# Down products of the experts as three rounded products, with the down weights split once per expert

## The diff under test

The hidden rows and the down weights are each written as a rounded high part and the rest, both float32r, and the down product becomes high times high, high times low and low times high. The weights of an expert are split at its start: ScalarE casts them in two pieces of 1024 columns and VectorE subtracts, on both engines ahead of the gate and up pieces of the next expert. The hidden rows are split once per block, with a further subtraction on VectorE at the end of its work for the block. The down weights of the expert after the next are loaded as soon as the raw ones are split. The diff also clears some semaphores in an earlier phase and orders their allocation anew.

```diff
@@ experts: tiles
-        hT = sb("hiddenT", [P, F // P, P])
+        d_high, d_low = sb("down_high", [P, 2 * WD], F32R), sb("down_low", [P, 2 * WD], F32R)
+        hT_high, hT_low = sb("hidden_highT", [P, F // P, P], F32R), sb("hidden_lowT", [P, F // P, P], F32R)
...
+        DOWN_PIECES = 2
+        down_piece = lambda u, n: slice(u * WD + n * D, u * WD + (n + 1) * D)
@@ sync
-            def next_d(e, u, first):
-
-                held(sp, downed, first * 2 + 2 * SH, g.passed)
-                load_d(1 - u, of(g.w_down, e))
+            def next_d(e, u):
+
+                held(sp, d_split, e * DOWN_PIECES + DOWN_PIECES, g.passed)
+                load_d(u, of(g.w_down, e + 1))
@@ tensor, project
-                held(pe, h_kept, n + 1, g.passed)
+                held(pe, h_split, n + 1, g.passed)
...
                 for half in range(2):
                     for k in range(F // P):
-                        mm = nc.tensor.matmul(y_ps[half][:], hT[:, k, :], down[:, w(half, k)], start=(k == 0),
+                        nc.tensor.matmul(y_ps[half][:], hT_high[:, k, :], d_high[:, w(half, k)], start=(k == 0),
+                                         stop=False)
+                        nc.tensor.matmul(y_ps[half][:], hT_high[:, k, :], d_low[:, w(half, k)], start=False, stop=False)
+                        mm = nc.tensor.matmul(y_ps[half][:], hT_low[:, k, :], d_high[:, w(half, k)], start=False,
                                               stop=(k == F // P - 1))
@@ scalar, begin and body
                 if not isinstance(e, int) or e:
+                    held(act, downed, first * 2 + (2 * SH - 2), g.passed)
+                act.wait_ge(d_in[u], 16 if isinstance(e, int) and e == 0 else i * 16 + (16 if u else 32))
+                for n in range(DOWN_PIECES):
+                    nc.scalar.copy(d_high[:, down_piece(u, n)], down[:, down_piece(u, n)]).then_inc(d_cast, 1)
+                if not isinstance(e, int) or e:
                     held(act, gated, first + SH, g.passed)
...
-                nc.scalar.copy(hT[:], h_ps[:, 0:F].rearrange("p (k t) -> p k t", k=F // P)).then_inc(h_kept, 1)
+                nc.scalar.copy(hT_high[:], h_ps[:, 0:F].rearrange("p (k t) -> p k t", k=F // P)).then_inc(h_kept, 1)
@@ vector, begin and body
             def begin(e, u, i, first, last):
+                for n in range(DOWN_PIECES):
+                    held(dve, d_cast, e * DOWN_PIECES + (n + 1), g.passed)
+                    at = down_piece(u, n)
+                    nc.vector.tensor_tensor(d_low[:, at], down[:, at], d_high[:, at], ALU.subtract).then_inc(d_split, 1)
                 if not last:
                     split_gu(e + 1, 1 - u)
...
+                dve.wait_ge(h_kept, n + 1)
+                nc.vector.tensor_tensor(hT_low[:], h_ps[:, 0:F].rearrange("p (k t) -> p k t", k=F // P), hT_high[:],
+                                        ALU.subtract).then_inc(h_split, 1)
```

More of the change, by code:

```diff
@@ L119, in in_projection @@
         bank = [ctx.enter_context(nc.psum_tensor(f"p1_bank{b}", [P, 512], F32)) for b in range(8)]
+        last_out, conv_out, stored0, stored1, rows_out0, rows_out1, parts_out = sems(
+            nc, ctx, "last_out", "conv_out", "feat_stored0", "feat_stored1", "rows_out0", "rows_out1", "parts_out")
         (small_in, state_turned, state_kept, zeroed, x_zeroed, xt_ready, xt_act, xt_dve, w_in0, w_in1,
-         acc_ready, feat_ready, glu_ready, last_turned, last_kept, last_out, conv_step, conv_out, stored0,
-         stored1, rows_ps, rows_ready, rows_out0, rows_out1, tail_out, high_ready, low_ready, parts_out) = sems(
+         acc_ready, feat_ready, glu_ready, last_turned, last_kept, conv_step, rows_ps, rows_ready, tail_out, high_ready,
+         low_ready) = sems(
             nc, ctx, "small_in", "state_turned", "state_kept", "units_zeroed", "x_zeroed",
             "xt_ready", "xt_act", "xt_dve", "w_in0", "w_in1", "acc_ready", "feat_ready", "glu_ready", "last_turned",
-            "last_kept", "last_out", "conv_step", "conv_out", "feat_stored0", "feat_stored1", "rows_ps",
-            "rows_ready", "rows_out0", "rows_out1", "tail_out", "high_ready", "low_ready", "parts_out")
+            "last_kept", "conv_step", "rows_ps", "rows_ready", "tail_out", "high_ready", "low_ready")
         w_arrived = (w_in0, w_in1)
@@ L770, in _ @@
             sp.dma_start(table[:], g.page_table.rearrange("b n -> (b n)").partition_broadcast(P)).then_inc(table_in, 16)
+            sp.sem_clear(range(g.passed.num + 1, k_in[0].num))
             sp.wait_ge(zeroed, 3)
@@ L1484, in experts @@
         gu_in, d_in, y_added = (gu_in0, gu_in1), (d_in0, d_in1), (y_added0, y_added1)
+        d_cast, d_split, h_split = sems(nc, ctx, "d_cast", "d_split", "h_split")
+        DOWN_PIECES = 2
+        down_piece = lambda u, n: slice(u * WD + n * D, u * WD + (n + 1) * D)
         PIECES = 4
@@ L1530, in load_d @@
                              w.rearrange("(k p) f -> p k f", p=P)).then_inc(d_in[u], 16)
-            sp.sem_inc(d_in[1], 16)
             of = lambda w, e: w[0][ds(e, 1)].rearrange("a r c -> (a r) c")
@@ L1553, in store @@
                     sp.dma_start(g.y[half][ds(n * P, P), :], y[half][:]).then_inc(y_out, 16)
+            sp.wait_ge(d_split, DOWN_PIECES)
+            load_d(0, g.w_down[0, 1])
             next_gu(0, 0)
@@ L1560, in pair @@
                 for u in (1, 0):
[L1561 to L1564, removed]
+                    next_d(i * 2 + (2 - u), u)
                     if gu_left - 1 + u > 0:
@@ L1569, in _ @@
             pair(E // 2 - 2, 1)
-            pair(E // 2 - 1, 0)
         @block.gpsimd
@@ L1661, in body @@
                 if m is not None:
-                    held(pe, d_in[u], own * 16 + (i * 16 + 16), g.passed)
+                    held(pe, d_split, own * DOWN_PIECES + (i * (2 * DOWN_PIECES) + (2 - u) * DOWN_PIECES), g.passed)
                     project(n - 1, own if u else 1 - own)
                 elif not isinstance(n, int) or n:
+                    pe.wait_ge(d_split, DOWN_PIECES)
                     project(n - 1, 0)
@@ L1673, in begin @@
                 held(pe, gu_split, e * PIECES + PIECES, g.passed)
[L1675 to L1678, removed]
             turn(0)
             blocks(pe, body, begin)
-            pe.wait_ge(d_in[0], (E // 2 + 1) * 16)
+            pe.wait_ge(d_split, (E + 1) * DOWN_PIECES)
             project(last_block(pe) + (SH - 1), 0)
```

## The program it belongs to

```python
def swiglu(x, w_gate, w_up, w_down):
    return (jax.nn.silu(x @ w_gate) * (x @ w_up)) @ w_down
...
    def run(args):
        xs, rw, e = args
        return swiglu(xs, w_gate[e], w_up[e], w_down[e]) * rw[:, None].astype(xs.dtype)
...
    routed = routed_experts(t, idx, wts, w_gate, w_up, w_down)
    shared = swiglu(t, w_sh_gate, w_sh_up, w_sh_down)
    return (routed + shared).reshape(shp)
```

## The kernel as it stood

| what | value |
|---|---|
| time, median of 3 runs (lowest to highest) | 4392.95 us (4379.84 to 4406.06) |
| the profiled execution: its own time, its span | 4406.06 us, 4406.8 us |
| TensorE busy over the span | 3781.5 us (86%) |
| VectorE, ScalarE, GpSimd busy over the span | 2218.8, 1567.3, 1214.7 us |
| 2900 to 3500 us, inside the expert phase: TensorE, VectorE, ScalarE busy | 590.58, 267.69, 233.77 of 600 us |
| the same stretch: granted TensorE clock, DMA share | 1.00, 0.84 |
| 3500 to 4100 us: TensorE, VectorE, ScalarE busy | 595.17, 244.63, 213.27 of 600 us |

### Profiler output for the unedited kernel

The page is one execution under the profiler, slowest core; times in us unless marked ns, Lnnn a source line. Parts: engine busy times, 40 slices in busy tenths (PEclk is TensorE's granted clock), DMA queues, the critical chain, the costliest instruction groups (busy, mean ns, idle before and its releaser), DMA issues. The chain is left out here.

```text
span 4406.8 us, 68669 instructions
## 1 busy us (share of the span) xinstructions
PE 3781.5 (86%) x20727; PEld 2487.4 (56%) x20729; DVE 2218.8 (50%) x4209; ACT 1567.3 (36%) x3225; POOL 1214.7 (28%) x1019
## 2 busy tenths in 40 slices
PE   7999995888699888868882879999999999999960
PEld 4444444666566665534441656667666676677640
DVE  1701995777555554446655234444444443434538
ACT  1011113666445444333331224433434333433420
POOL 0012200000133333300002754444444444444430
PEclk9999997999899998978886999999999999999985
DMA  3013426330399999932214249987888876877956
GB/s 109 17 48 121 154 64 164 77 78 11 124 407 397 389 406 373 372 116 64 65 54 131 91 132 256 282 247 185 224 214 244 246 190 157 239 169 189 269 131 215
DMA packets 362775, 817.67 MB, mean 186 GB/s; under 512 B 32488, under 2 KB 212072, under 8 KB 327270
## 3 DMA queue, kind: packets, MB, share of 16 engines
q0 software_dynamic: 121760, 487.71, 36.3%
q1 hardware_dynamic: 240846, 327.71, 23.5%
HBM read 659.59 MB, written 156.10 MB: 185 GB/s over the span
## 5 line engine op out<-in xcount | busy, mean ns | idle before, releaser
L1588 POOL DMA_INDIRECT y_s<-y_rows,scatter_now x322 | 543.9, 1689 | 419.2 <-DVE scatter_now L1757 231.9
L1647 PE MATMUL y_ps<-down_w,hiddenT 128*128 (+1 forms) x1416 | 638.5, 594 | 1.3 <-DVE y_rows L1758 1.3
L1656 PE MATMUL gate_up_ps<-gu_high,x_highT 128*128 128x512 f32 x1416 | 574.1, 405 | 31.0 <-DVE x_lowT L1739 23.2
L198 PE MATMUL p_bank<-xT,wcol 128*128 128x512 f32 (+1 forms) x1600 | 592.9, 531 | 2.5 <-ACT rows L300 1.1
L1658 PE MATMUL gate_up_ps<-gu_high,x_lowT 128*128 128x512 f32 x1416 | 557.6, 394 | 0.0
L1657 PE MATMUL gate_up_ps<-gu_low,x_highT 128*128 128x512 f32 x1416 | 556.5, 393 | 0.0
L198 PEld LDWEIGHTS p_bank<-xT,wcol 128*128 128x128 f32 x1600 | 279.1, 191 | 299.3 <-issue 296.8
L1647 PEld LDWEIGHTS y_ps<-down_w,hiddenT 128*128 128x128 f32 x1416 | 255.5, 190 | 257.0 <-issue 256.4
L1745 DVE TENSOR_TENSOR gu_low<-gu_raw,gu_high 128x1024 fp32r<-128x1024 f32 x260 | 301.1, 1221 | 111.3 <-ACT gu_high L1695 107.5
L1580 POOL DMA_INDIRECT x_rows<-x_s,gather_now x179 | 179.8, 1004 | 582.9 <-DVE gather_now L1733 515.8
L1767 DVE TENSOR_TENSOR hidden<-silu_gate,gate_up_ps 128x256 f32<-128x256 f32 x177 | 74.2, 419 | 517.0 <-ACT silu_gate L1717 517.0
(11 more groups left out here) (268 smaller groups left out, 5394.5 us busy)
## 6 DMA issues: line engine op xcount, KB each, us to landing
gu_raw<-in_w_gate_dram SPq DMA_DIRECT2D x64, 1024.0 KB, 12.1
gu_raw<-in_w_up_dram SPq DMA_DIRECT2D x64, 1024.0 KB, 15.9
down_w<-in_w_down_dram SPq DMA_DIRECT2D x64, 1024.0 KB, 7.0
wcol<-in_w_in_dram SPq DMA_DIRECT2D x20, 512.0 KB, 3.9
x_s<-x SPq DMA_DIRECT2D x17, 512.0 KB, 2.8
out_dram<-rows POOLq DMA_DIRECT2D x8, 1024.0 KB, 7.7
x_res<-in_x_prompt_dram SPq DMA_DIRECT2D x16, 512.0 KB, 3.5
y_s<-y_rows SPq DMA_DIRECT2D x32, 256.0 KB, 2.0
```

The costliest lines, as they stand in the source:

```text
L198: mm = nc.tensor.matmul(bank[c][:, 0:n], wcol[u][:, k, :], xT[:, k, s:s + n], start=(k == 0), stop=(k == KT - 1))
L1588: pool.indirect_dma_start(out=g.y[half], out_offset=bass.IndirectOffsetOnAxis(ap=to[half][:], axis=0), in_=y[half][:], in_offset=None, com ...
L1647: mm = nc.tensor.matmul(y_ps[half][:], hT[:, k, :], down[:, w(half, k)], start=(k == 0), stop=(k == F // P - 1))
L1656: nc.tensor.matmul(out, x_high[:, k, :], both(gu_high, k), start=(k == 0), stop=False)
```

## A guess before measuring

The prediction took TensorE to set the pace in the expert phase: 127 us saved by the down product, less 90 us of new waits for VectorE, gives 37 us less. It forecast 4360 us, with 8 chances in 10 for 4300 to 4412 us.

## Timing with the edit

Change in run time: +1.9%.

The changed kernel takes 4478.66 us (median of 4 runs, 4465.06 to 4499.95); the kernel before took 4399.51 us beside it. The ratio is 1.0191, 95% interval 1.0155 to 1.0227: about 79 us slower. The profiled execution has its own time of 4465.06 us and a span of 4463.2 us.

A forecast was written before the change was run, and what follows sets the result against it.

The forecast's parts named there:

- What the product saves per block: Down product in each block: twelve float32r matmuls take 2.72 us where plain float32 ones take about 3.44, saving 0.72 us.
- That all 177 blocks earn it, 127 us: Expert phase, TensorE: the 0.72 us saved by the down product counts in each of 177 blocks, 127 us in all.
- The added work at an expert's start: Where VectorE begins an expert early, its added split work makes 0.6 to 1 us new wait, about 49 experts, some 45 us.
- That late scatters add another 45 us: Where VectorE begins late after waiting for a scatter, nearly all added work shows: about 3 us for some 15 experts.
- The slower way that the prediction named: VectorE late at nearly every expert: 64 pay 3 us each, 65 us more, 4458 us; slower by over 0.5%: chance 0.20.

## Looking back

### Why the prediction failed

The change was predicted to save 37 us (4360 us); it cost 79 us (4478.66 against 4399.51 us). The sum was 127 us saved by the shorter product, less 90 us of new waits. **The runs put 7 us and 86 us in their place.** With the split of the down weights cut to 8 of 1024 columns and everything else kept (its routed down products are then of wrong weights), the changed kernel took 4393.0 us, 7 us less than the kernel before beside it (4400.1 us). So the split costs 86 us, because TensorE has to wait behind it at each expert's start; that is what makes the kernel slower than before. **The main cause of the error is the saving: of 127 us, 7 arrived.** "First" and "second" below are the first and second blocks of 128 rows of a routed expert.

**What the product saves per block: right.** Predicted were 0.72 us; the blocks that are neither first nor second nor the shared expert's went from 10.01 to 9.34 us in the median, 0.67 us.

**That all 177 blocks earn it, 127 us: the step that failed.** In the changed kernel only the 50 blocks that are neither the shared expert's nor first nor second ones became shorter, by 33.5 us together. The traces of the kernel before and of the one with hardly any split show where the saving went: 176 blocks at 0.67 us would be 118 us, and the phase became 3 us longer instead. Of these 121 us, 89 are missing in the 46 second blocks, which grew from 10.43 to 11.69 us, 18 in the 63 first ones, and 13 in the 17 blocks of the shared expert, which wait for their gathers and stayed at 212 and 214 us.

Why second blocks grew: their rows are gathered during the first block, and the prediction passed over a line of the diff that moves this gather behind something. The loads of the next weights stood in the sync queue behind a wait for the last down product of the expert before, and now behind the split alone. The gate load starts 1.03 us ahead of the gather, where it had started 2.1 us behind it, and the gather takes 7.9 in place of 4.7 us. The Trainium skill, "DMA: Bandwidth & Descriptors", section "Queues, rings and completion order", says that each DMA engine takes turns between its queues packet by packet. By that a gather is slowed by a load that shares its engines; the gather's times here agree, but the turns themselves were not read from a trace. With hardly any split, moving the loads from 1.0 us ahead of the gather to 0.2 and 1.2 us behind it took 4393.0 us to 4359.3 and 4346.0 us: 47 of the missing 120 us are shown to be the order of loads and gather. In the changed kernel as it is, letting GpSimd copy the row numbers, which starts the gather 2.4 us earlier in the block and ahead of the loads, took it from 4478.7 to 4428.1 us: 50 us come back with an earlier gather, and that run can't tell its lateness from its order.

**The added work at an expert's start, 0.6 to 1 us of wait for 49 experts (45 us): right place, too small.** The prediction counted VectorE's two pieces (2.3 us). That is what sets the delay: the hidden product starts 2.14 us later than before, in the first blocks of all 63 experts but the last VectorE works without a gap from its first down piece to it, and the median first block went from 10.02 to 11.46 us. By the means (11.62 us with the split, 10.12 us with hardly any) the split costs 1.5 us in each of the 63, 94 us in all. What the prediction left out is ScalarE, which casts the down pieces ahead of the gate and up pieces that VectorE needs: with VectorE's subtraction cut away and ScalarE's casts kept, the hidden product still starts 1.66 us later than before, and the kernel took 4500.7 us. So either engine's share is enough for most of the delay. Put into the kernel before, with the old float32 product, a split of the same size costs 182 us.

**That late scatters add another 45 us: not so.** VectorE's waits for them fell from 137.5 us to 7.9 us. A later VectorE finds them landed: with hardly any split, and so VectorE early again, they were 79.6 us. That the 90 us of both terms come so near the measured 86 us is luck: one was half of what it should be, and the other took up the rest.

**What had no term at all: the clock.** Behind some waits of 0.8 to 2.2 us TensorE runs at half its clock for a while, where matmuls start 0.43 us apart in place of 0.23. That happened in 3 stretches of the routed part before (20.5 us) and in 34 after (116 us); of 47 pairs of such waits at an expert's start, 26 were followed by one. Over all blocks the gate and up products beyond their median duration rose by 37.6 us (from 11.1 to 48.7) and the down products by 16.7 us, 54 us together. Half of the 95.5 us more at half clock is 48 us (an estimate of what it can cost), so nearly all of the 54 can be the clock. This is read from one trace of each kernel and no run isolates it; it is a part of the costs above and not a further one, and some of it may have hidden behind the gather.

The slower way that the prediction named (VectorE late at every expert, 192 us less 127 us, 4458 us) came close in time and had the right place, but both of its terms were far off the measured 86 and 7 us.

Open is how the split and the late gather overlap (the 86 us and the 50 us can't be added), why the same split costs 182 us with the old product, and what would bring the rest of the saving: the best kernel here without the split is 50 us under the one before, not 118. A kernel with VectorE's part of the split alone, and one with the whole split and the loads behind the gather by 2 us, were not run.

### What to carry to other kernels

Count first in which blocks a saving can be earned: where an engine has no slack, it counts only in blocks whose next input is already there. When a wait in a DMA queue is replaced by another, look at what stood behind it in the same queue; loads that come free earlier can overtake a small gather on which the bounding engine depends. And work that two engines do in a chain can bind on both: follow what each of them has without a gap before the product that is waited for, since taking work off one leaves the other's.

### What the runs showed of the hardware that was not expected

- Less work on VectorE did not make the kernel faster: with its 2.4 us per expert cut and the casts kept it took 4500.7 us in place of 4478.7, since the block became shorter while the gather did not (8.1 us).
- A gather of 128 rows of 4 KB takes 4.7 us in the median when the gate load starts 2.1 us behind it (the down weights' load 1.3 us behind), and 6.3, 7.5 and 7.9 us with the 2 MB of gate and up loads 1.2 and 0.2 us behind and 1.0 us ahead.
- An increment placed behind the gather on GpSimd's queue lets the load start about 0.2 us behind the gather's beginning, while the gather's record on GpSimd takes 1.01 us: it does not mark the end of the issue.
- Two waits of TensorE of only 1.09 and 0.82 us, at the end of one block, stood ahead of a stretch at half the clock, and so did 25 more pairs of waits of 0.8 to 2.0 us; 21 other pairs did not.
